# The input projection of an mLSTM layer as Strassen products of two token blocks by two weight units

## The edit

Two weight units of 128 columns (A) and two blocks of 512 tokens (B), each split in two halves of the 2048 channels, form a 2 by 2 problem: its four 128 by 512 outputs come from 7 products of 8 matmuls, in the Winograd form of Strassen's scheme. Units are paired as (q, k), (v, v), (o, z), (o, z) for each head, and a group is one such pair with one of the two pairs of token blocks; head 0's q, k and v are computed plainly (256 matmuls), all else in 60 groups. Each group accumulates in two PSUM banks, and the products of two neighbouring groups alternate by a fixed list of slots. Sums of weight halves go to VectorE and GpSimd, sums of token halves are made once. v, o and z now come out channel-major: v goes through a transposing DMA in SBUF; the normalised tile of each chunk, written in bf16 by ScalarE, goes through one too, and is then multiplied by the gates channel-major and stored so that the output projection reads it without a transpose. The key is scaled by the input gate in place of v. The first layer's output weights are cast to bf16 in DRAM beforehand, like those of the second layer, whose output weights are now cast later.

```diff
-        def vzp():
...
-                for n0, n1, bank in ((0, 256, 0), (256, 768, 1 + i % 2)):
...
-                        yield Op("pe", lambda: P_.matmul(PS[bank][:, 0:n1 - n0], lhsT=XT[tb][:, c, t0:t0 + 128],
-                                                         rhs=WV[par][:, c, n0:n1], start=(c == 0), stop=(c == KC - 1)),
...
+        GL = []
+        for h in range(NH_A):
+            qv = [(h, 0, 0), (h, 1, 0), (h, 0, 1), (h, 1, 1)] if h else []
+            go = [(h, 2, 0), (h, 2, 1), (h, 3, 0), (h, 3, 1)] if h < NH_A - 1 else [(h, 2, 0), (h, 3, 0), (h, 2, 1), (h, 3, 1)]
+            GL += qv + go
...
+            for w in range(2, NW):
+                yield lambda: w < 3 or w - 3 in wd
+                yield from wu(w, 0)
+                yield from wu(w, 1)
+
+        def xsum():
+            for p in range(2):
+                a, b = 2 * p, 2 * p + 1
+                yield lambda: at("qkp") >= 4 * b + 3 and at("gates") >= b
...
+                for out, i0, i1, op in ((fx(0), b11, b22, ALU.add), (fx(2), b21, b11, ALU.subtract), (fx(1), b12, b22, ALU.subtract)):
+                    yield Op("dve", lambda: V.tensor_tensor(out=out[0], in0=i0[0], in1=i1[0], op=op), R=i0[1] + i1[1], W=out[1],
...
+                for x in (b22, b11):
+                    yield Op("act", lambda: A_.activation(out=x[0], in_=x[0], func=AF.Copy, scale=-1.0), R=x[1], W=x[1], cost=3.6,
...
+                e, E, x = ("dve", V, 2.3) if p else ("pool", G, 7.5)
+                for out, i1 in ((b21, b22), (b12, b11)):
+                    yield Op(e, lambda: E.tensor_tensor(out=out[0], in0=out[0], in1=i1[0], op=ALU.subtract), R=i1[1], W=out[1],
...
+        def wsum():
+            for w in range(2, NW):
+                yield lambda: at("wu") >= 2 * w + 1
+                a11, a12, a21, a22 = half(w, 0, 0), half(w, 0, 1), half(w, 1, 0), half(w, 1, 1)
+                for j, (out, i0, i1, op) in enumerate(((ew(w, 0), a11, a22, ALU.add), (ew(w, 2), a21, a22, ALU.add),
+                                                       (ew(w, 1), a11, a12, ALU.add), (a12, a12, a22, ALU.subtract),
+                                                       (a21, a21, a11, ALU.subtract))):
+                    yield lambda: j > 2 or w < 4 or (w - 2, (0, 2, 3)[j]) in pd
+                    e, E, x = ("pool", G, 2.2) if j > 2 else ("dve", V, 0.65)
...
+            for i, (out, in_) in enumerate(ca + cb):
+                yield lambda: at("slot") >= 10 + 2.45 * i
...
+        SLOT = ((0, 0), (3, 1), (5, 2), (8, 3), (9, 4), (11, 5), (13, 6))
+
+        def grp():
+            for slot, n, k in sorted((7 * n + s_, n, k) for n in range(len(GL)) for s_, k in SLOT):
+                h, pr, p = GL[n]
+                w, a, b = 4 * h + pr, 2 * p, 2 * p + 1
+                pb, qb = 2 * (n % 2), 2 * (n % 2) + 1
...
+                wo, xo, bank, need, sums = (
+                    lambda: (ew(w, 0), fx(0), pb, ((n - 2, "c11") if n > 1 else None), 0),
+                    lambda: (half(w, 1, 1), fx(2), pb, (n, "copy"), 0),
+                    lambda: (ew(w, 2), xq(a, 0), qb, (n, "copy"), 1),
+                    lambda: (ew(w, 1), xq(b, 1), pb, (n, "snap"), 2),
+                    lambda: (half(w, 0, 0), fx(1), qb, (n, "c21"), 2),
+                    lambda: (half(w, 0, 1), xq(a, 1), pb, (n, "t12"), 3),
+                    lambda: (half(w, 1, 0), xq(b, 0), qb, (n, "c12"), 4))[k]()
+                yield lambda: ((need is None and (3, pb) in evs or need in evd) and (w, sums) in ws and at("xsum") >= p)
+                for c in range(8):
+                    yield Op("pe", lambda: P_.matmul(PS[bank], lhsT=wo[0][:, c, :], rhs=xo[0][:, c, :], start=(k == 0 and c == 0),
...
+        def gev(par):
...
+                yield ce(PS[qb], pb, qk)
+                evd.add((n, "copy"))
...
+                yield ce(AGS, pb, "AGS")
+                evd.add((n, "snap"))
...
+                yield Op("dve", lambda: V.tensor_tensor(out=t21, in0=AGS, in1=PS[qb], op=ALU.subtract), R=["AGS", qk], W=[k21],
...
+                yield Op("dve", lambda: V.tensor_tensor(out=t12, in0=t21, in1=PS[pb], op=ALU.subtract), R=[k21, pk], W=[k12],
...
+                yield Op("dve", lambda: V.tensor_tensor(out=out, in0=PS[qb], in1=t12, op=ALU.add), R=[qk, k12], W=[key],
...
+        def vtr():
...
+                    yield Op("sp", None, R=[("VTA", tb % 2, u)], W=[("VN", tb, u)], cost=1.0,
+                             dma=dict(slot=f"vn{tb}{u}", out=VN[:, 4 * tb:4 * tb + 4, u * 128:(u + 1) * 128],
+                                      in_=VTa[:, tb % 2, u, :], transpose=True))
...
-                yield Op("dve", lambda: V.scalar_tensor_tensor(out=HN[q], in0=PS[b][:, 0:256], scalar=s(4), in1=GG[i % 3],
...
+                yield Op("act", lambda: A_.activation(out=HB[i % 4], in_=PS[b][:, 0:256], func=AF.Identity, bias=s(1), scale=s(3)),
...
-                yield Op("dve", lambda: V.scalar_tensor_tensor(out=HB[i % 8], in0=HN[q], scalar=s(3),
...
+        def hbt():
...
+                yield Op("sp", None, R=[("HB", i % 4)], W=[("HT", i % NHT)], cost=0.6,
+                         dma=dict(slot=f"ht{i % NHT}", out=HT[i % NHT], in_=HB[i % 4], transpose=True))
...
+        def htg():
...
+                yield Op("dve", lambda: V.tensor_tensor(out=HT[j], in0=HT[j], in1=GT[:, :, t * 128:(t + 1) * 128], op=ALU.mult),
...
+                yield Op("sp", None, R=[("HT", j)], W=[("MIDA", t, h)], cost=0.5,
...
-                         dma=dict(slot=f"ag{i}", out=MGA[i], in_=mida[t * 128:(t + 1) * 128, :], transpose=True))
+                         dma=dict(slot=f"ag{i}", out=MGA[i].rearrange("p a b -> p (a b)"), in_=mida[t]))
```

More of the change, by code:

```diff
@@ L21 @@
 LN_EPS = 1e-5
-VW = 258
 class KB:
@@ L306, in build @@
         xtk = [[("XT", i, j) for j in range(4)] for i in range(4)]
[L307 to L320, removed]
@@ L321, in build @@
-        U = [tile("W", 20 + 2.0625 * i, [528], F32, [("U", i)]) for i in range(4)]
-        o = 40.5
+        XT = [tile("XXHH"[i], 16 * (i % 2), [KC, 512], BF16, xtk[i]) for i in range(4)]
+        fxk = [[[("FX", p, i)] for i in range(3)] for p in range(2)]
+        FX = [[tile("XH"[p], 32 + 8 * i, [8, 512], BF16, fxk[p][i]) for i in range(3)] for p in range(2)]
+        qtk = [("QTa", tb) for tb in range(4)]
+        ktk = [("KTa", tb) for tb in range(4)]
+        knk = [("KN", tb) for tb in range(4)]
@@ new lines, in build @@
+        vak = [("VTA", j, u) for j in range(2) for u in range(2)]
+        QTa = tile("X", 56, [S], BF16, qtk)
+        KTa = tile("X", 60, [S], BF16, ktk)
+        KN = tile("H", 56, [NT, 128], BF16, knk)
+        VTa = tile("H", 60, [2, 2, 512], BF16, vak)
+        rwk = [[("RW", i, u, f) for u in range(2) for f in range(2)] for i in range(3)]
+        RW = [tile("W", 8 * i, [2, KC, 128], BF16, rwk[i]) for i in range(3)]
+        ewk = [[("EW", i, j) for j in range(3)] for i in range(2)]
+        EW = [tile("W", 24 + 6 * i, [3, 8, 128], BF16, ewk[i]) for i in range(2)]
@@ new lines, in build @@
+        vnk = [("VN", tb, u) for tb in range(4) for u in range(2)] + ["VN1"]
+        VN = tile("W", 36, [NT, 272], BF16, vnk)
+        U = [tile("W", 44.5 + 2.0625 * i, [528], F32, [("U", i)]) for i in range(6)]
+        sck = [[("SC", i)] for i in range(3)]
+        SC = [tile("W", 56.875 + 2 * i, [512], F32, sck[i]) for i in range(3)]
+        AGS = tile("W", 62.875, [512], F32, ["AGS"])
+        gtk = [[("GT", c, tb) for c in range(2) for tb in range(4)]]
+        GT = tile("W", 64.875, [2, S], BF16, gtk[0])
@@ new lines, in build @@
+        hbk = [[("HB", i)] for i in range(4)]
+        HB = [tile("W", 72.875 + 0.5 * i, [256], BF16, hbk[i]) for i in range(4)]
+        NHT = 12
+        htk = [[("HT", i)] for i in range(NHT)]
+        HT = [tile("W", 74.875 + 0.5 * i, [2, 128], BF16, htk[i]) for i in range(NHT)]
+        cbk = [[("CB", i)] for i in range(2)]
+        c32k = ["C32"]
+        C32 = tile("W", 80.875, [264], F32, c32k)
+        CB = [tile("W", 81.9375 + 0.53125 * i, [264], BF16, cbk[i]) for i in range(2)]
+        stmk = [[("STM", i)] for i in range(3)]
@@ L324, in wt @@
+        STM = [tile("W", 83 + 0.25 * i, [128], BF16, stmk[i]) for i in range(3)]
+        kwk = [[("KNW", i)] for i in range(3)]
+        KNW = [tile("W", 83.75 + 0.25 * i, [128], BF16, kwk[i]) for i in range(3)]
+        WW, FL, DB = [tile("W", 84.5 + 0.5 * i, [128], F32, [n]) for i, n in enumerate(("WW", "FL", "DB"))]
+        SST = tile("W", 86, [2, 16], F32, ["SST"])
+        o = 78.375
         def wt(kb_, shape, dt, keys):
@@ L328, in wt @@
             return t
[L329 to L340, removed]
+        GI, SPF, BP, AL, TMP, TRIU = [wt(0.5, [128], F32, [n]) for n in ("GI", "SPF", "BP", "AL", "TMP", "TRIU")]
         ROW = wt(2, [4, 128], F32, ["ROW"])
@@ L344, in build @@
         WG = wt(0.5, [KC, 16], BF16, ["WG"])
-        SST = wt(0.125, [2, 16], F32, ["SST"])
-        assert o <= 76.5, o
```

(109 more changed lines are left out.)

422 lines of the change are left out of this document (242 added, 180 removed).

## What the kernel has to compute

```python
# layer A (mLSTM): x [2048 tokens, 2048] of one core
u = x @ w_in                      # 2048 -> 8208: q 1024, k 1024, v 2048, o 2048, z 2048, gates 16
q, k = split(silu(causal_depthwise_conv(qk, width=4)))
h = mlstm_chunkwise(q, k, v, ig, log_sigmoid(fg))     # 8 heads, 128 wide keys, 256 wide values
h = head_layernorm(h) * head_g
y = (sigmoid(o) * h * silu(z)) @ w_out
x = layernorm(ALPHA * x + y)
# layer B: k, v = x @ kv_w; q, z = x @ b_w_in; 16 heads of stick-breaking attention, gate, w_out, layernorm
```

## The kernel as it stood

| | |
|---|---|
| time, two runs | 2607.48 and 2763.80 us, median 2685.64 us |
| time of the profiled execution | 2606.15 us |
| its span, slowest core (all cores) | 2604.5 us (2584.3 to 2604.5 us) |
| granted TensorE clock, mean of each core | 0.989 to 0.993 |
| busy: TensorE, VectorE, ScalarE, GpSimd | 2523.7, 1592.8, 891.3, 1052.0 us |
| share of the chain that ended last: L892, L566, L731, L518 | 31%, 26%, 15%, 6% |

### Its profile

One profiled execution on the slowest core, in us unless ns is written; L12 is line 12 of the kernel. 1 busy time (PEld: TensorE's weight loads), 2 busy tenths in 40 slices (PEclk: granted clock), 3 DMA queues, 4 the chain that ended last, 5 costly groups with the idle time before them and its releaser, 6 DMA issues.

```text
span 2604.5 us, 38771 instructions; the slowest of 8 cores (2584.3 to 2604.5 us)
## 1 busy us (share of the span) xinstructions
PE 2523.7 (97%) x13315; PEld 1273.2 (49%) x13315; DVE 1592.8 (61%) x2805; ACT 891.3 (34%) x1573; POOL 1052.0 (40%) x1006
## 2 busy tenths in 40 slices
PE   7999999999999999999999999999999999978997
PEld 3565555555555664444444444444444444433443
DVE  3755555555655555664577666666666667745665
ACT  2433333333333322333344444444333344421111
POOL 3333333333333222433455444444444455432533
PEclk9999999999999999999999999999999999989999
DMA  9888769595966468874564555655555555696762
GB/s 159 139 120 117 107 100 129 77 135 81 134 89 100 111 118 219 229 216 117 112 117 95 116 111 109 106 108 113 102 107 110 112 108 118 129 150 175 255 215 81
DMA packets 473742, 335.06 MB, mean 129 GB/s; under 512 B 413520, under 2 KB 446416, under 8 KB 461776
## 3 DMA queue, kind: packets, MB, share of 16 engines
q1 hardware_dynamic: 451984, 197.25, 34.8%
q0 software_dynamic: 21568, 135.35, 30.9%
HBM read 273.86 MB, written 92.27 MB: 141 GB/s over the span
## 4 chain that ended last, share of the span: by engine, by line
PE 90%; DMA 4%; DVE 3%; POOL 2%; issue 1%; ACT 1%; SPq 0%; DVEq 0%; POOLq 0%; ACTq 0%
PE PSA L892 31%; PE PSA L566 26%; PE PSA L731 15%; PE PSA L518 6%; PE PSA L1058 5%; PE PSA L973 4%; DMA REGX<-REGW 2%; PE PSA L506 1%; DVE REGW L1000 1%; DMA REGX<-x_t 1%; POOL REGW L1026 1%; PE PSA L619 1%; PE PSA L617 1%; POOL REGW L756 1%; PE PSA L623 1%
## 5 line engine op out<-in xcount | busy, mean ns | idle before, releaser
L892 PE MATMUL PSA<-REGH,REGX 128*128 128x512 bf16 x4096 | 976.8, 380 | 6.5 <-DVE REGW L899 6.5
L1000 DVE TENSOR_TENSOR_SCAN REGW<-PSA,REGW 128x512 f32<-128x512 f32 (+3 forms) x640 | 682.7, 1090 | 304.5 <-ACT PSA L978 233.2
L566 PE MATMUL PSA<-REGH,REGX 128*128 128x256 bf16 (+1 forms) x4096 | 701.7, 326 | 0.0
L1026 POOL TENSOR_TENSOR REGW<-REGW 128x1024 bf16<-128x1024 f32 (+7 forms) x384 | 526.9, 1389 | 339.4 <-DVE REGW L1000 178.7
L892 PEld LDWEIGHTS PSA<-REGH,REGX 128*128 128x128 bf16 x4096 | 397.1, 98 | 463.9 <-issue 10.2
L566 PEld LDWEIGHTS PSA<-REGH,REGX 128*128 128x128 bf16 x4096 | 395.8, 98 | 229.6
L978 ACT ACTIVATE PSA<-PSA 128x512 f32<-128x512 f32 (+3 forms) x640 | 327.0, 519 | 279.4 <-PE PSA L973 272.8
L904 ACT CAST REGW<-PSA 128x512 bf16<-128x512 f32 x192 | 112.4, 585 | 370.8 <-PE PSA L892 367.4
L973 PE MATMUL PSA<-REGW 128*128 128x512 bf16 (+3 forms) x640 | 219.9, 349 | 8.5 <-DVE REGW L1000 8.5
L731 PE MATMUL PSA<-REGH,REGX 128*128 128x512 bf16 x1024 | 223.6, 380 | 1.9 <-DVE REGW L734 1.0
L731 PE MATMUL PSA<-REGX,REGW 128*128 128x512 bf16 x1024 | 222.0, 379 | 1.3 <-DVE REGW L734 1.3
(11 more groups left out here) (121 smaller groups left out, 1954.5 us busy)
## 6 DMA issues: line engine op xcount, KB each, us to landing
REGX<-wb POOLq DMA_DIRECT2D x64, 512.0 KB, 4.3
y<-REGW SPq DMA_DIRECT2D x26, 1024.0 KB, 5.1
REGH<-a_wv POOLq DMA_DIRECT2D x32, 768.0 KB, 16.3
wb<-kv_w POOLq DMA_DIRECT2D x32, 512.0 KB, 9.3
wb<-b_w_in POOLq DMA_DIRECT2D x32, 512.0 KB, 9.0
REGW<-y SPq DMA_DIRECT2D x14, 1024.0 KB, 7.0
REGW<-x SPq DMA_DIRECT2D x13, 1024.0 KB, 6.1
REGH<-a_wqk POOLq DMA_DIRECT2D x16, 512.0 KB, 24.9
```

What stands on the lines that cost most here:

```text
L566: yield Op("pe", lambda: P_.matmul(PS[bank][:, 0:n1 - n0], lhsT=XT[tb][:, c, t0:t0 + 128], rhs=WV[par][:, c, n0:n1], start=(c == 0), stop= ...
L892: yield Op("pe", lambda c=c: P_.matmul(PS[bank], lhsT=WS[i % 4][:, c, :], rhs=X1[tb][:, c, :], start=(c == 0), stop=(c == KC - 1)), R=[f"W ...
L1000: yield Op("dve", lambda: V.tensor_tensor_scan(out=RR[slot][:, lo:hi][:, ::-1], data0=PS[bank][:, 0:w][:, ::-1], data1=mk[:, ::-1], initia ...
L1026: yield Op("pool", lambda: G.tensor_tensor(out=AA[:, (pos + b0) * 128:(pos + b1) * 128], in0=RR[slot][:, lo + 1:hi + 1], in1=RR[slot][:, l ...
```

## Forecast, written ahead of the run

TensorE was taken to bound the kernel where the change acts: 2607 - 103 (matmuls gone) + 20 (late evictions) + 15 (start) + 5 (late weights) - 5 (plain mixed tile) = 2539 us; likeliest 2540, range 2500 to 2625.

## On the chip

The edit cost 4.2% of the run time.

The change makes the kernel slower: 2719.78 us against 2614.28 us (medians of 11 and 10 executions), a ratio of 1.042 with the interval 1.038 to 1.046.

What follows compares the result with a forecast made beforehand.

Steps and rivals of the forecast that it cites:

- 480 of 4096 matmuls go, worth 103 us at 0.215 us each: Input projection: 4096 matmuls of 512 columns or their equal become 3616; at 0.215 us each this saves 103 us.
- the forecast's 114 and 101: Input projection: a head takes 114 us before the change and about 101 us after it.
- Twenty us for late evictions: Interleaved products: two or three other products cover each eviction; 20 us allowed for late ones.
- VectorE at 77 of 101 us: Input projection, per head: VectorE's work rises from 67 of 114 us to about 77 of 101, fuller but not the limit.
- The DMA as a share: Input projection: DMA share, 0.78 to 0.79 before, rises to some 0.93 with 16 MB of new transposes, about 74 us.
- 5 us for late weights: Input projection: allowance of 5 us for weights landing late on the tighter DMA.
- The way I named as the strongest to the other side: Input projection: DMA saturates, each of 30 weight pairs comes 5 us late, 150 us in all, ending at about 2650 us.
- the other allowances of the sum: Added to the forecast sum: 20 us late evictions, 15 us start, 5 us late weights, less 5 us mixed tile.
- Fifteen us at the start: Start of the input projection: the second pair's token sums stand ahead of the second group, costing 15 us.
- Five us gained where the mixed tile comes in plain: Where the mixed tile is loaded without a transpose: a gain of 5 us.

## Looking back

### Why the prediction was wrong

The forecast was 2540 us, faster by 67; measured were 2719.78, slower by 4.2%. **Main cause:** the change puts transposing DMAs that it adds or brings closer to their use (key, value, normalised tile) in front of ScalarE and TensorE, which work through their programs in order. A key's transpose landed 5.8 us after its issue (median) before, and 6.0 us now, amid the casts of later weights to bf16. But before it landed 93 us (median) ahead of its use, and now mostly right at its use. ScalarE waits 100 to 132 us for the key alone, and with it the evictions and TensorE. With all three kinds of transpose issued as plain copies, in the same order, the kernel took 2605.53 us (0.9996 of before), and the last matmul of the input projection started at a median of 925 us over the cores, against 1051 in the changed kernel; with the casts left out instead it started at 926. With the static order alone altered, so that it counts on the key 10 us later, the wait for the key fell to 8 to 30 us and the kernel took 2670.75 and 2686.06 us.

- *480 of 4096 matmuls go, worth 103 us at 0.215 us each: held.* TensorE has 1504 instructions fewer. With the copies 982 passed in the 200 us from 430 us on, at a clock of 1.00. At that rate a head's 511 (448 of the products, 63 of the recurrence) take 104 us; before, 2413 passed in 400 us, so that a head's 703 took 117. The difference is 13 us, as in the forecast's 114 and 101.
- *Twenty us for late evictions, VectorE at 77 of 101 us: enough.* TensorE waited 4 us at evictions in the changed kernel and 7 us with the copies (slowest cores). With the copies VectorE was busy 82 of 100 us, and TensorE 97.7 to 99.4.
- *The DMA as a share: this step failed.* I priced the new transposes as 74 us of all engines, reckoned a share of 0.93, and allowed 5 us for late weights. The share was 0.79 and 0.74 in the two stretches of 200 us from 300 us on, and the weights landed in 7.8 us. What counted was the time from the wish to issue one transpose to its landing, set against how far ahead of its use it is issued, and who stands in line behind it: ScalarE's 100 to 132 us at the key were put at nothing. The key moves from an operand that TensorE reads, transposed a head ahead, to one that ScalarE scales as soon as it is there; the forecast put no duration on that. The way I named as the strongest to the other side had a DMA that comes too late, but the weights', not the transposes'. (Its 2650 us is 2607 - 103 + 150; with the other allowances of the sum it would be 2689.)
- *No price for the clock.* In the changed kernel TensorE idled 121 us between 90 and 1040 us on the slowest core, up to 18 us at a time, and around such waits its clock stood at the lower level, 1.2 GHz: for 119 us there, in 68 of which matmuls ran, which is some 34 us of work by an estimate. On the eight cores it was 93 to 141 us, with the copies 35 to 61, before none. The Trainium skill, "TensorE: Matmul & The Clock Gate", section "HAM oscillation — how this bites in real kernels", describes this: waits for DMA between bursts of matmuls throttle the array again. The trace agrees, with a clock of 0.50 between 640 and 655 us, around the end of a wait of 18 us. The steady 0.81 for 159 us on the same core is another thing: TensorE hardly paused then, and the four cores without it ended the projection no earlier.
- *Together:* the projection ended 153 us after the 909 us of the forecast (971.6 - 103 + 20 + 15 + 5), on the slowest core.
- *Fifteen us at the start: too little.* With the copies, 1001 matmuls passed between 90 and 330 us; at the 982 per 200 us of the later stretch it would be 1178, so 177 or 36 us are lost there. TensorE idled 29 us of it, 10 of them behind one normalised tile and 6 at one eviction. How much of the 36 us is due to the token sums, which are made in that stretch and for which the 15 us stood, is not shown. Windows of that run:

```profile
90.00:210.00 120.00, 101.74 (x474) 46.39 (x473) 97.22 (x241) 61.15 (x111) 63.71 (x66) 0.90 0.56 96
210.00:330.00 120.00, 109.06 (x527) 51.23 (x526) 84.03 (x212) 58.47 (x121) 68.22 (x79) 0.94 0.70 119
430.00:530.00 100.00, 99.41 (x495) 47.41 (x494) 81.64 (x204) 56.02 (x113) 65.43 (x74) 1.00 0.70 128
530.00:630.00 100.00, 97.71 (x487) 46.58 (x485) 81.60 (x204) 54.61 (x111) 66.54 (x75) 1.00 0.68 129
```

- *Five us gained where the mixed tile comes in plain: the stretch took 17 us longer.* Before, the output projection's first matmul ran at 926 us, 45 us ahead of the projection's last. Now it waits until 1077.9 us, 16 us behind it. The chain that ended last there, 1000 to 1110 us (start us, us, what):

```profile
1061.69 0.56 ACT REGW L849
...
1062.87 1.35 SPq L160
1064.37 1.59 SPq L160
1066.11 2.58 SPq L160
1068.80 0.51 SPq L160
1069.41 0.45 SPq L160
1069.94 1.21 SPq L160
1071.24 1.02 SPq L160
1072.42 5.19 DMA REGW<-mida
```

Seven issues of the sync queue and the load of the mixed tile stand in a row behind the last tile. Why they have to (a group holds 1024 tokens, so the last gates come for all of them at once, while the kernel before finished its chunks one by one) is read from the two programs and was not tried by a run.

Of the 153 us by which the projection ended late, 124 came back with the copies (1061.7 to 937.4 on the slowest core); 21 of the other 29 are the start. In the profiled execution with the copies, 2588.06 us, the projection ended 34 us earlier than before and the output projection took 19 us more (241.1 against 221.9); that left 18 us against the profiled execution before, and nothing in the ratio.

The Trainium skill, "DMA: Bandwidth & Descriptors", section "Issuing engines are not separate DMA queues", says that the DMAs which ScalarE, SyncE and GpSimd issue run on the same 16 DMA engines. The traces agree: beside the casts that GpSimd issues a transpose of key or value lands 7.4 us after its issue by the sync queue (median), without them after 2.6. How the loss divides between the sync queue's issues, the DMA engines and the transposing itself stays open: the copies landed after 6.4 us, hardly sooner, but held the sync queue for less than half the time (162 us against 350 between 90 and 920 us). Made alone, the copies of key and value ended the projection 79 us earlier, those of the normalised tile 24, all three 126.

### What to carry to other kernels

When an operand comes to pass through a DMA, price the whole way from its producer to its landing under the traffic of that stage, in the place where an in-order engine will wait for it, and not only the bytes: here 74 us of DMA time forecast nothing, while transposes that in-order engines had to wait for cost over 110. Look whether the lead of the DMA before its consumer has shrunk (the key landed 93 us ahead of its use before, and mostly at its use after), and whether a static schedule believes a landing time that the trace doesn't show (for the key alone that was worth 34 to 49 us). Moving some transposes to a second issuing engine is no easy way out: the Trainium skill, in the section "Silent corruption: two transposing streams in flight at once" of the same page, says that two such streams must not overlap; no run here shows it.

### What the runs showed of the hardware

- A transpose of 128 KB holds the sync queue 1.2 us at the least, and under the casts up to 12.7 us; without the casts at most 2.5 us, and a plain copy 0.5 to 0.6 us in the median.
- The cores spread, and the slowest counts: the projection ended within 2.4 us over the eight cores before, within 39 us after the change and within 24 us with the copies.
- A steady clock of 0.81 came on pairs of cores: for 139 to 159 us on cores 0 and 1 and on cores 4 and 5 in the changed kernel, on 0 and 1 without the casts and on 6 and 7 with copies of key and value, and for 560 us on 2 and 3 with copies of the tile. Between 90 and 1040 us the other cores of these runs showed 1.00 and 0.50 alone.
- A short bf16 multiplication of VectorE, 0.28 us by itself, stretched until a GpSimd operation ended. From the timeline of the changed kernel (start us, us, engine, line):

```profile
167.97 0.28 DVE L865 TENSOR_TENSOR REGW<-REGW 128x256 bf16<-128x256 bf16 x1
...
168.66 2.12 POOL L449 TENSOR_TENSOR REGW<-REGW 128x1024 bf16<-128x1024 bf16 x1
...
168.84 2.08 DVE L865 TENSOR_TENSOR REGW<-REGW 128x256 bf16<-128x256 bf16 x1
```

The second L865 takes 2.08 us and ends with GpSimd's L449; its mean is 0.628 us where the median is 0.284. The Trainium skill, "SBUF — State Buffer", section "SBUF: two separate sides", has VectorE and GpSimd take turns at one pair of ports, each for a whole instruction, when the VectorE operation has two inputs in SBUF, as here; the trace agrees, with these 2.08 us. It happened with the copies as well (mean 0.617), so it is not what made the difference.
